# Gate products of an attention branch, moved between the items of its banded attention

## The chip, the cores and the metric

The kernel runs on one core of a Trainium2 chip. Its engines work side by side, each in the order of its own queue, and wait for one another by semaphores: TensorE (matrix products, transposes), VectorE and ScalarE (elementwise work, exponentials, copies out of PSUM), GpSimd and SyncE (which here issue DMAs). The metric is the device time of one execution in microseconds.

## The reference, cut to what matters

The kernel computes two transformer blocks over 512 tokens of width 1024. The change lies in the second block, in the attention branch of its hybrid mixer:

```python
# h: (1, 512, 1024); 16 query heads of 64, 4 key/value heads; window of 128 tokens to each side
q, k = rotary_2(q, pos), rotary_2(k, pos)
scores = einsum('bnqhrd,bnkhd->bnhrqk', q_blocks, k_band) * 64 ** -0.5    # blocks of 128 queries
scores = where(valid, scores, -inf)                  # up to three blocks of 128 keys
probs = softmax(concatenate([scores, sink], -1))[..., :-1]
attn = einsum('bnhrqk,bnkhd->bnqhrd', probs, v_band) # -> (512, 1024)
branch_attn = attn @ w_branch_attn                   # 1024 x 1024
g_ssd, g_attn = split(sigmoid(h @ w_gates))          # each 1024 wide
out = (g_ssd * branch_ssd + g_attn * branch_attn) @ w_mix_out
```

So the gate `h @ w_gates` needs only `h`, which stands long before the attention, and the branch product needs the attention's whole result.

## The kernel before, in words

All activations lie transposed in SBUF, as slots of 128 features by 512 tokens. Slots have numbers; `BIG` begins at 16, `RES` at 60, `TMP` at 68. A linear layer of width 1024 is eight *products*: each makes 128 output features, reads one *unit* of weights (128 x 1024, 512 KB) and sums over eight blocks. In every block a product splits both factors in a high and a low part and issues three kinds of matmul (high by high, high by low, low by high) in two halves of 256 tokens: 6 matmuls a block, 48 a product (`product_tile`). The sums go to two PSUM banks, `acc[0]` and `acc[1]`, taken in turn.

The units come in a fixed order through a ring of four slots. SyncE loads a unit once `lo_done` shows its slot's last raw content as split; ScalarE makes the high half (`split_hi`, line 282), which waits for the load and, by `units_used`, for the product that used the slot before; VectorE subtracts it to get the low half (`split_lo`, line 288), which waits for ScalarE's `hi_done`. The calls of the two stand in the stages' code, so a split has a fixed place in each engine's queue.

The order of all work is the order of the code: each engine has a list of stages, and within the attention a loop over *items*. An item is one pair f of query heads (eight pairs, one for each slot of 128 features) and one block qt of 128 queries: item = 4 f + qt, 32 in all. An item has two key blocks where qt is 0 or 3, and three where it is 1 or 2. For an item

- TensorE makes the scores of both heads (`scores`, line 1670) into one of two pairs of PSUM banks, two items ahead;
- VectorE adds the band and takes the minimum (`masked`, line 1755), with small operations on the row statistics;
- ScalarE takes the exponential (`softmax`, line 1714);
- VectorE forms the reciprocal and scales (`combine`, line 1775);
- TensorE transposes the probabilities (`turn`, line 1681), and ScalarE copies them to SBUF (`turned`, line 1727);
- when the four items of a pair are done, TensorE multiplies with the values (`values`, line 1691, one chunk of four beside each item of the next pair), and ScalarE and VectorE split the result (`result`, lines 1733 and 1779).

In round `it` of its loop TensorE issues scores(it+2), turn(it) and a chunk of values; ScalarE softmax(it), turned(it-1); VectorE masked(it), combine(it-1). After the attention, `gated_pe` issues for each of eight output tiles a gate product and a branch product (line 307); ScalarE takes the sigmoid of the first (line 1547), VectorE multiplies by the second and adds to the mix (lines 1568 and 1570). Then the mixing splits the sum (lines 1802 and 1808) and multiplies it by its weights.

Of the kernel before, what the change touches and what calls it, by code (L numbers as in the profile page):

```python
# [18 lines left out]
F32 = mybir.dt.float32  # L19
F32R = mybir.dt.float32r  # L20
ALU = mybir.AluOpType
# [141 lines left out]
def build(nc, dram, out):  # L163
    ctx = ExitStack()
    with ctx:
# [1368 lines left out]
        def gated_act(act, stage, first, blocks):  # L1534
            if not first:
                act.wait_ge(ev("s_pv"), 2 * CH * (SSD_TILES + 1))
            per = 1 + len(blocks)

            def body(i):
                for j in range(4):  # L1540
                    u, t = Units(UB[stage] + per * j, i, 4 * per), Tiles(TB[stage] + 2 * j, i, 8)
                    tile_done(act, u)
                    if 4 * i + j >= 2:
                        evacuated(act, t + (-3))
                        if first:
                            act.wait_ge(ev("mixed"), 4 * i + j - 1)
# [7 lines left out]
        def gated_dve(dve, stage, first, blocks):  # L1554
            per = 1 + len(blocks)

            def body(i):
                for j in range(4):
                    u, t = Units(UB[stage] + per * j, i, 4 * per), Tiles(TB[stage] + 2 * j, i, 8)
                    n = 8 * first + 4 * i + j  # L1560
# [6 lines left out]
                    if first:  # L1567
                        dve.tensor_tensor(g, g, acc[(t + 1).bank][:], ALU.mult).then_inc(acc_free[(t + 1).bank], 1)
                        evacuated(dve, t + 1)
                        dve.tensor_tensor(m, m, g, ALU.add).then_inc(ev("mixed"), 1)  # L1570
                    else:
                        dve.tensor_tensor(m, g, acc[(t + 1).bank][:], ALU.mult).then_inc(acc_free[(t + 1).bank], 1)
# [5 lines left out]
        WQ, WK, WV, WOH, WOL, W_SOFT = BIG, BIG + 8, BIG + 10, BIG + 12, BIG + 20, BIG + 28  # L1578
# [72 lines left out]
        def w_turned(f, b):  # L1651
            return RES + 8 * (f % 2) + 4 * b

        W_ITEMS = N_Q * CH

        def win_pe(pe):
# [27 lines left out]
            def values(f, c):  # L1684
                pe.wait_ge(ev("w_wt"), nth("w_wt", 8 * (f + 1)))
                if f >= 2 and c == 0:
                    pe.wait_ge(ev("wo_lo"), nth("wo_lo", f - 1))
                for b in range(2):
                    lo, hi = P * max(0, c - 1), P * min(CH, c + 2)
                    v = A[:, WV + f // 4, c * P + 64 * b:c * P + 64 * b + 64]  # L1690
                    mm = pe.matmul(acc[f % 2][64 * b:64 * b + 64, lo:hi], v, A[:, w_turned(f, b) + c, lo:hi],
                                   start=(c == 0), stop=(c == 3), skip_group_check=True)
                if c == 3:
                    mm.then_inc(ev("w_o"), 1)
            scores(0)
            scores(1)
            for it in range(W_ITEMS + CH):
                if it + 2 < W_ITEMS:
                    scores(it + 2)
                if it < W_ITEMS:  # L1700
                    turn(it)
                if it >= CH:
                    values(it // CH - 1, it % CH)

        def win_act(act):
# [13 lines left out]
            def turned(it):  # L1719
# [3 lines left out]
                if qt == 0 and f >= 2:  # L1723
                    act.wait_ge(ev("w_o"), nth("w_o", f - 1))
                for b in range(2):
                    t = w_turned(f, b) + first
# [4 lines left out]
            def result(f):  # L1731
                act.wait_ge(ev("w_o"), nth("w_o", f + 1))
                act.activation(AR[:, WOH + f], acc[f % 2][:], ACT.Copy).then_inc(ev("wo_hi"), 1)
            for it in range(W_ITEMS + 6):
# [4 lines left out]
                if it >= 9 and it % CH == 1:  # L1739
                    result(it // CH - 2)  # L1740
# [3 lines left out]
        def win_dve(dve):  # L1744
# [32 lines left out]
            def result(f):  # L1777
                dve.wait_ge(ev("wo_hi"), nth("wo_hi", f + 1))
                dve.tensor_tensor(AR[:, WOL + f], acc[f % 2][:], AR[:, WOH + f].bitcast(F32),
                                  ALU.subtract).then_inc(ev("wo_lo"), 1)  # L1780
            for it in range(W_ITEMS + 7):
# [4 lines left out]
                if it >= 10 and it % CH == 2:  # L1786
                    result(it // CH - 2)
# [557 lines left out]
```

## Time and profile before

| | us |
|---|---|
| median of 3 timed runs | 2873.45 |
| lowest, highest | 2872.85, 2886.37 |
| the profiled execution | 2865.89 |
| its span, first to last instruction | 2864.2 |
| TensorE busy, matmuls | 2687.2 (94%) |
| VectorE busy | 1449.7 (51%) |
| ScalarE busy | 1313.3 (46%) |
| mean granted clock of TensorE | 0.977 |

The profile is one execution. Busy time counts an instruction from start to end; matmuls are pipelined, so their busy times overlap and a busy TensorE may still have room. PEld is TensorE's weight load. In the rows of a timeline the first number is the start, the second the time from the start of the first to the end of the last of the instructions merged in it; brackets give the idle time ahead of it and who ended that. A float32 matmul of the scores or values is recorded as two. The granted clock is a share of the full 2.4 GHz.

### The profile page before, as it was taken

Reading aid. Unit: us, or ns where it says so; the run is one execution under the profiler, and the core shown is the slowest. Engines: PE = TensorE matmul, PEld = TensorE weight load, DVE = VectorE, ACT = ScalarE, POOL = GpSimd, SP = SyncE. Lnnn points to the kernel's source line nnn. Section 1 sums busy time; section 2 is a strip of 40 time slices with the busy share of each in tenths; the row PEclk is TensorE's granted clock in tenths of the full one; section 3 lists DMA queues with packets and bytes.
Section 4 is the critical chain, followed back from the end, with each engine's and each line's share of the span. In section 5 each row is a group of like instructions: output and inputs, shape, how many; then the busy total and the mean of one; then the engine's idle time right before and its main releaser. Section 6 shows DMA issues by size and latency. Waiting matters only on the chain.

```text
span 2864.2 us, 52690 instructions
## 1 busy us (share of the span) xinstructions
PE 2687.2 (94%) x20858; PEld 2433.2 (85%) x20858; DVE 1449.7 (51%) x2488; ACT 1313.3 (46%) x2055; POOL 81.7 (3%) x155
## 2 busy tenths in 40 slices
PE   7998999999998799999889999999989988999998
PEld 7985789999895579999777777699849987899998
DVE  3233466653425656664467778722583444433333
ACT  3335355542326545552438788722672345333322
POOL 0000000000000000000001211100000000000000
PEclk9999999999999999999989999999999999999999
DMA  7310122233321022223225554432203223222232
GB/s 180 120 66 0 59 71 98 96 103 104 104 95 37 15 67 95 98 98 105 83 84 169 173 187 154 154 107 89 81 1 128 87 81 103 67 95 97 97 104 71
DMA packets 74017, 273.96 MB, mean 96 GB/s; under 512 B 9610, under 2 KB 9642, under 8 KB 73504
## 3 DMA queue, kind: packets, MB, share of 16 engines
q1 hardware_dynamic: 60816, 217.42, 22.4%
q0 software_dynamic: 13072, 54.69, 6.2%
q8 instruction: 96, 1.57, 0.2%
q14 instruction: 33, 0.27, 0.0%
HBM read 264.93 MB, written 7.14 MB: 95 GB/s over the span
## 4 chain that ended last, share of the span: by engine, by line
PE 84%; DVE 8%; ACT 4%; DMA 2%; issue 2%; POOL 0%; DVEq 0%; SPq 0%; ACTq 0%; POOLq 0%
PE acc L307 72%; PE ps L1316 2%; PE ps L1318 2%; PE ps L633 1%; DMA w_raw<-in_stream 1%; PE ps L348 1%; DVE big L1755 1%; DVE res_tmp L1132 1%; DVE big L1050 1%; DMA res_tmp<-scratch_rows 1%; DVE res_tmp L390 1%; PE acc L647 1%; PE ps L622 1%; DVE x_split L401 0%; PE ps L1325 0%
## 5 line engine op out<-in xcount | busy, mean ns | idle before, releaser
L307 PE MATMUL acc<-x_split,w_hi 128*128 128x256 f32 x8352 | 1311.5, 280 | 37.7 <-DVE x_split L401 13.7
L307 PEld LDWEIGHTS acc<-x_split,w_hi 128*128 128x128 f32 x8352 | 1119.7, 190 | 48.7 <-issue 35.2
L307 PE MATMUL acc<-x_split,w_lo 128*128 128x256 f32 x4176 | 821.9, 278 | 0.0
L288 DVE TENSOR_TENSOR w_lo<-w_raw,w_hi 128x1024 fp32r<-128x1024 f32 x405 | 493.4, 1222 | 633.9 <-ACT w_hi L282 633.9
L282 ACT ACTIVATE w_hi<-w_raw 128x1024 fp32r<-128x1024 f32 x405 | 425.3, 1055 | 601.1 <-PE acc L307 582.7
L307 PE MATMUL acc<-big_r,w_hi 128*128 128x256 f32 x4160 | 655.5, 279 | 12.2 <-DVE big_r L1128 4.5
L307 PEld LDWEIGHTS acc<-x_split,w_lo 128*128 128x128 f32 x4176 | 636.8, 190 | 0.0
L307 PEld LDWEIGHTS acc<-big_r,w_hi 128*128 128x128 f32 x4160 | 561.9, 189 | 14.9 <-issue 8.5
L307 PE MATMUL acc<-big_r,w_lo 128*128 128x256 f32 x2080 | 419.8, 278 | 0.0
L307 PEld LDWEIGHTS acc<-big_r,w_lo 128*128 128x128 f32 x2080 | 321.6, 189 | 0.0
L1426 ACT ACTIVATE res_tmp<-res_tmp 128x512 f32<-128x512 f32 (+3 forms) x256 | 122.7, 552 | 14.7 <-DVE res_tmp L1449 13.2
L772 ACT ACTIVATE res_tmp<-acc,par 128x512 f32<-128x512 f32 x88 | 68.2, 775 | 115.9 <-PE acc L307 115.6
L795 DVE SCALAR_TENSOR_TENSOR res_tmp<-acc,par,res_tmp 128x511 f32<-128x511 f32 x88 | 65.9, 748 | 99.2 <-ACT res_tmp L772 99.2
L1454 DVE TENSOR_TENSOR res_tmp<-res_tmp 128x640 f32<-128x640 f32 x128 | 102.2, 819 | 13.3 <-ACT res_tmp L1426 13.3
L1316 PE MATMUL ps<-res_tmp,big 128*64 128x512 f32 (+3 forms) x256 | 87.0, 445 | 6.6 <-DVE res_tmp L1454 6.6
L1189 DVE SCALAR_TENSOR_TENSOR big<-acc,par,big 128x510 f32<-128x510 f32 (+3 forms) x96 | 71.9, 749 | 35.4 <-ACT big L1179 24.4
L1318 PE MATMUL ps<-res_tmp,big 128*64 128x128 f32 (+3 forms) x256 | 85.0, 434 | 0.0
L1297 POOL DMA_DIRECT2D res_tmp<-scratch_rows x128 | 68.7, 536 | 301.6 <-PE ps L1318 216.6
L899 ACT ACTIVATE big<-acc 128x512 f32 x32 | 19.1, 597 | 116.5 <-PE acc L307 116.5
L798 DVE SCALAR_TENSOR_TENSOR res_tmp<-acc,par,res_tmp 128x510 f32<-128x510 f32 x88 | 65.9, 749 | 12.8 <-DVE res_tmp L795 0.3
L1318 PEld LDWEIGHTS ps<-res_tmp,big 128*64 128x64 f32 x256 | 34.6, 138 | 34.2 <-issue 27.0
L777 ACT ACTIVATE res_tmp<-res_tmp 128x512 f32<-128x512 f32 x44 | 27.9, 634 | 63.7 <-DVE small L803 63.7
(253 smaller groups left out, 2106.8 us busy)
## 6 DMA issues: line engine op xcount, KB each, us to landing
w_raw<-in_stream SPq DMA_DIRECT2D x405, 512.0 KB, 3.2
res_tmp<-scratch_rows POOLq DMA_DIRECT2D x128, 320.0 KB, 6.8
scratch_bias<-res_tmp POOLq DMA_DIRECT2D x1, 2560.0 KB, 54.8
res_tmp<-in_x SPq DMA_DIRECT2D x2, 1024.0 KB, 7.5
res_tmp<-scratch_bias POOLq DMA_DIRECT2D x8, 256.0 KB, 4.0
scratch_x<-res_tmp POOLq DMA_DIRECT2D x1, 2048.0 KB, 6.6
res_tmp<-scratch_x POOLq DMA_DIRECT2D x1, 2048.0 KB, 8.6
out<-res_tmp SPq DMA_DIRECT2D x8, 256.0 KB, 2.2
```

Source lines behind the costliest of these rows:

```text
L282: act.activation(w_hi[:, u.slot], w_raw[:, u.slot], ACT.Copy).then_inc(hi_done, 1)
L288: dve.tensor_tensor(w_lo[:, u.slot], w_raw[:, u.slot], w_hi[:, u.slot].bitcast(F32), ALU.subtract).then_inc(lo_done, 1)
L307: mm = pe.matmul(a[:, h], w, AR[:, x + k, h], start=(k == 0 and w is wh and x == hi and h.start == 0), stop=(k == total - 1 and w is wl), ...
L772: act.activation(x, acc[t.bank][:], ACT.Identity, bias=col(f"cb{f}", tile), scale=col(f"cw{f}", tile + 88)).then_inc(ev("conv_now"), 1)
L795: dve.scalar_tensor_tensor(x[:, 1:S], a[:, 0:S - 1], col(f"cw{f}", tile + 44), x[:, 1:S], ALU.mult, ALU.add).then_inc(ev("conv_tap1"), 1)
L798: dve.scalar_tensor_tensor(x[:, 2:S], a[:, 0:S - 2], col(f"cw{f}", tile), x[:, 2:S], ALU.mult, ALU.add).then_inc(acc_free[t.bank], 1)
L1189: ins = dve.scalar_tensor_tensor(o, i, col("cw2", m + 24 * j), o, ALU.mult, ALU.add)
L1297: pool.dma_start(part(b, c), src).then_inc(ev(f"s_row_in{b}{c}"), 16)
L1316: pe.matmul(o[:, c * P:S], x, rows_buf(b)[:, FORE[c]:FORE[c] + LEN[c]], start=(c == 0), stop=False, skip_group_check=True)
L1318: mm = pe.matmul(o[:, 0:LENB[c]], x, rows_buf(b)[:, BACK[c]:BACK[c] + LENB[c]], start=False, stop=(c == 3), skip_group_check=True)
L1426: ins = act.activation(x, x, ACT.Exp, bias=tab[:, 0, c, ds(head, 1)])
L1454: dve.tensor_tensor(w, w, cb, ALU.mult).then_inc(ev("s_w"), 1)
```

## The change

The eight gate products leave the stage after the attention and become parts inside it. In items 0, 1 and 2 of each pair f, blocks 0 to 2, 3 to 5 and 6 to 7 of gate product f stand between scores and turn. In its round 4 f + 3 ScalarE copies the finished gate sum to a slot (`gate`), without the sigmoid, and makes the high half of the unit four further on; in its own round 4 f + 3 VectorE makes the low half. The gate sums keep one of the two `acc` banks and the values the other, so the values are made in one lump in the first item of the next pair, and each result must be split before the next values start. The turned probabilities have one set of slots where they had two; the results lie where the queries were (`WOH` at `BIG`), the gates where the results were, and the mixing's halves move likewise. After the attention eight branch products run with `linear_pe`; ScalarE takes the sigmoids ahead of them, and VectorE multiplies, splits a unit and adds. The weight stream is put in the new order.

```diff
--- before
+++ after
-    ("br_attn", 16, (8,)), ("mix_out", 8, (8,)), ("xq", 8, (8,)), ("xkv", 16, (8,)),
+    ("g_attn", 16, None), ("br_attn", 8, (8,)), ("mix_out", 8, (8,)), ("xq", 8, (8,)), ("xkv", 16, (8,)),
-UNITS = {"br_ssd": 24}
+UNITS = {"br_ssd": 24, "g_attn": 8}
...
+        def product_part(pe, u, t, hi, lo, first, last):
+            if first == 0:
+                pe.wait_ge(acc_free[t.bank], t.in_bank + 1)
+                pe.wait_ge(lo_done, u.count + 1)
+            a = acc[t.bank]
+            for k in range(first, last):
+                wh = w_hi[:, u.slot, k * P:(k + 1) * P]
+                wl = w_lo[:, u.slot, k * P:(k + 1) * P]
+                for w, x in ((wh, hi), (wh, lo), (wl, hi)):
+                    for at in range(0, S, HALF):
+                        mm = pe.matmul(a[:, at:at + HALF], w, AR[:, x + k, at:at + HALF],
+                                       start=(k == 0 and w is wh and x == hi and at == 0),
+                                       stop=(k == BLK - 1 and w is wl), skip_group_check=True)
+            if last == BLK:
+                mm.then_inc(units_used, 1)
...
-        WQ, WK, WV, WOH, WOL, W_SOFT = BIG, BIG + 8, BIG + 10, BIG + 12, BIG + 20, BIG + 28
+        WQ, WK, WV, WOH, GATE, WOL, W_SOFT = BIG, BIG + 8, BIG + 10, BIG, BIG + 12, BIG + 20, BIG + 28
...
-        def w_turned(f, b):
-            return RES + 8 * (f % 2) + 4 * b
+        def w_turned(b):
+            return RES + 4 * b
...
+        def gate_tile(j):
+            return Units(UB["g_attn"] + j), Tiles(TB["g_attn"] + 2 * j)
+        W_OUT = Tiles(TB["g_attn"] + 1).bank
+        GATE_BLOCKS = ((0, 3), (3, 6), (6, 8))
...
-            def values(f, c):
+            def values(f):
                 pe.wait_ge(ev("w_wt"), nth("w_wt", 8 * (f + 1)))
-                if f >= 2 and c == 0:
-                    pe.wait_ge(ev("wo_lo"), nth("wo_lo", f - 1))
-                for b in range(2):
...
+                if f >= 1:
+                    pe.wait_ge(ev("wo_lo"), nth("wo_lo", f))
+                for c in range(CH):
+                    for b in range(2):
...
             scores(0)
             scores(1)
-            for it in range(W_ITEMS + CH):
+            for it in range(W_ITEMS + 1):
+                f, qt = divmod(it, CH)
                 if it + 2 < W_ITEMS:
                     scores(it + 2)
                 if it < W_ITEMS:
+                    if qt < len(GATE_BLOCKS):
+                        product_part(pe, *gate_tile(f), XH, XL, *GATE_BLOCKS[qt])
                     turn(it)
-                if it >= CH:
-                    values(it // CH - 1, it % CH)
+                if qt == 0 and f >= 1:
+                    values(f - 1)
...
-                if qt == 0 and f >= 2:
-                    act.wait_ge(ev("w_o"), nth("w_o", f - 1))
+                if qt == 0 and f >= 1:
+                    act.wait_ge(ev("w_o"), nth("w_o", f))
...
+            def gate(j):
+                u, t = gate_tile(j)
+                tile_done(act, u)
+                act.activation(A[:, GATE + j], acc[t.bank][:], ACT.Copy).then_inc(acc_free[t.bank], 1)
+                split_hi(act, u + RING)
+            for it in range(W_ITEMS + 3):
                 if it < W_ITEMS:
                     softmax(it)
                 if 1 <= it <= W_ITEMS:
                     turned(it - 1)
-                if it >= 9 and it % CH == 1:
-                    result(it // CH - 2)
+                if it < W_ITEMS and it % CH == 3:
+                    gate(it // CH)
+                if it >= 6 and it % CH == 2:
+                    result(it // CH - 1)
...
-            for it in range(W_ITEMS + 7):
+            for it in range(W_ITEMS + 4):
                 if it < W_ITEMS:
                     masked(it)
                 if 1 <= it <= W_ITEMS:
                     combine(it - 1)
-                if it >= 10 and it % CH == 2:
-                    result(it // CH - 2)
+                if it < W_ITEMS and it % CH == 3:
+                    split_lo(dve, gate_tile(it // CH)[0] + RING)
+                if it >= 7 and it % CH == 3:
+                    result(it // CH - 1)
+            dve.wait_ge(ev("wo_lo"), nth("wo_lo", N_Q))
+            dve.memset(small[:, 43:44], 0.0).then_inc(acc_free[W_OUT], N_Q)
...
         def br_attn_pe(pe):
-            pe.wait_ge(ev("wo_lo"), nth("wo_lo", N_Q))
-            gated_pe(pe, "br_attn", WOH, WOL, (8,), ("wo_lo", nth("wo_lo", 0)))
+            linear_pe(pe, "br_attn", WOH, WOL, ready=("wo_lo", nth("wo_lo", 0)))
+        def br_attn_act(act):
+            for j in range(KD):
+                act.activation(A[:, GATE + j], A[:, GATE + j], ACT.Sigmoid).then_inc(ev("gate"), 1)
+                split_hi(act, Units(UB["br_attn"] + j + RING))
+        def br_attn_dve(dve):
+            for j in range(KD):
+                u, t = Units(UB["br_attn"] + j), Tiles(TB["br_attn"] + j)
+                g, m = A[:, GATE + j], A[:, MIX + j]
+                dve.wait_ge(ev("gate"), j + 1)
+                tile_done(dve, u)
+                dve.tensor_tensor(g, g, acc[t.bank][:], ALU.mult).then_inc(acc_free[t.bank], 1)
+                split_lo(dve, u + RING)
+                evacuated(dve, t)
+                dve.tensor_tensor(m, m, g, ALU.add).then_inc(ev("mixed"), 1)
...
-        MH, ML = BIG, BIG + 8
+        MH, ML = BIG + 12, BIG
...
-        with_gates(g_attn, x["w_branch_attn_2"][0][heads], (8,)),
+        unit_stack(g_attn, (8,)), unit_stack(x["w_branch_attn_2"][0][heads], (8,)),
```

VectorE's queue from the last scaling of item 6 on (pair 1), before: the masking of item 8 (line 1755, recorded as ISA) and the combining of item 7 (1769 to 1775) follow.

```order
L1775 TENSOR_SCALAR big<-big,small 128x384
L1755 ISA big,small<-ps,big 128x256 [waits d_t,d_s]
L1755 ISA small 128x1
L1755 ISA big,small<-ps,big 128x256
L1755 ISA small 128x1
L1760 TENSOR_TENSOR small<-small 128x2 [waits d_max]
L1764 TENSOR_TENSOR small<-par,small 128x2 [waits w_neg]
L1769 TENSOR_TENSOR small<-small 128x2 [waits w_exp]
L1771 RECIPROCAL small<-small 128x2 [waits d_coef]
L1775 TENSOR_SCALAR big<-big,small 128x256 [waits d_recip]
```

VectorE's queue at the same place, after (scaling 1802, split 288, result 1806, masking 1782, combining 1796 to 1802):

```order
L1802 TENSOR_SCALAR big<-big,small 128x384
L288 TENSOR_TENSOR w_lo<-w_raw,w_hi 128x1024 [waits w_hi_done]
L1806 TENSOR_TENSOR big_r<-acc,big_r 128x512 [waits y_hi]
L1782 ISA big,small<-ps,big 128x256 [waits d_t,d_s]
L1782 ISA small 128x1
L1782 ISA big,small<-ps,big 128x256
L1782 ISA small 128x1
L1787 TENSOR_TENSOR small<-small 128x2 [waits d_max]
L1791 TENSOR_TENSOR small<-par,small 128x2 [waits w_neg]
L1796 TENSOR_TENSOR small<-small 128x2 [waits w_exp]
L1798 RECIPROCAL small<-small 128x2 [waits d_coef]
L1802 TENSOR_SCALAR big<-big,small 128x256 [waits d_recip]
```

Between the scaling of item 4 f + 2 and the masking of item 4 f + 4 there now stands the split of a weight unit, which waits for ScalarE's `w_hi_done`, and behind it the result's low half, which before stood a round earlier; the combining of item 4 f + 3 comes last.

TensorE's queue at items 6 and 7, before (transposes 1681, values 1691, scores 1670):

```order
L1670 MATMUL ps<-big 128x256 [waits d_max]
L1670 MATMUL ps<-big 128x256
L1681 MATMUL ps<-const,big 128x128 [waits d_wt,w_p]
L1681 MATMUL ps<-const,big 128x128 x5
L1691 MATMUL acc<-res_tmp,big 64x384 [waits d_wt]
L1691 MATMUL acc<-res_tmp,big 64x384
L1670 MATMUL ps<-big 128x384 [waits d_max]
L1670 MATMUL ps<-big 128x384
L1681 MATMUL ps<-const,big 128x128 [waits d_wt,w_p]
L1681 MATMUL ps<-const,big 128x128 x3
L1691 MATMUL acc<-res_tmp,big 64x256 [waits d_wt]
L1691 MATMUL acc<-res_tmp,big 64x256
```

TensorE's queue at items 6, 7 and 8, after (gate part 302, transposes 1697, scores 1686):

```order
L302 MATMUL acc<-x_split,w_hi 128x256 x4
L302 MATMUL acc<-x_split,w_lo 128x256 x2
L1697 MATMUL ps<-const,big 128x128 [waits d_wt,w_p]
L1697 MATMUL ps<-const,big 128x128 x5
L1686 MATMUL ps<-big 128x384 [waits d_max]
L1686 MATMUL ps<-big 128x384
L1697 MATMUL ps<-const,big 128x128 [waits d_wt,w_p]
L1697 MATMUL ps<-const,big 128x128 x3
L1686 MATMUL ps<-big 128x384 [waits d_max]
L1686 MATMUL ps<-big 128x384
L302 MATMUL acc<-x_split,w_hi 128x256 [waits w_lo_done,acc_free1]
L302 MATMUL acc<-x_split,w_hi 128x256 x3
```

The values are gone from here, a gate part's last rows stand ahead of item 6's transposes and the next pair's first gate part behind the scores; between the transposes of items 6 and 7 only one group of scores is left.

## Rows read from the trace of the kernel before

**Rows 1.** page, section 4, the chain that ended last, by engine
```profile
PE 84%; DVE 8%; ACT 4%; DMA 2%; issue 2%; POOL 0%; DVEq 0%; SPq 0%; ACTq 0%; POOLq 0%
```

**Rows 2.** windows: length, PE, PEld, DVE, ACT, POOL, clock, DMA, GB/s
```profile
2062.00:2082.00 20.00, 15.88 (x82) 8.39 (x78) 16.63 (x81) 15.55 (x58) 0.00 (x0) 0.83 0.04 16
...
2102.00:2122.00 20.00, 17.20 (x106) 8.21 (x104) 17.85 (x82) 16.49 (x59) 0.00 (x0) 1.00 0.00 1
```

**Rows 3.** waits of 2058:2148: who waits, for whom, us, times, longest
```profile
PEld ps L1681 <- DVE big L1775: 30.2, 32, 2.4
...
DVE big L1755 <- PE ps L1670: 5.9, 10, 1.0
```

**Rows 4.** line 1733, 2103:2137: count, ns min/median/max, first and last start
```profile
L1733 ACT ACTIVATE big_r<-acc x4: 605/606/607, 2105.8 to 2136.1; 128x512 fp32r<-128x512 f32 x4
```

**Rows 5.** timeline, TensorE's products: start us, us, engine, line, operation
```profile
2147.14 0.74 PE L307 MATMUL acc<-x_split,w_hi 128*128 128x256 f32 x4 [1.42 <-DVE big_r L1779]
...
2237.46 0.40 PE L307 MATMUL acc<-big_r,w_lo 128*128 128x256 f32 x2
```

**Rows 6.** timeline, TensorE inside the attention
```profile
2104.58 0.66 PE L1681 MATMUL ps<-const,big 128*128 128x128 f32 x4 [0.45 <-DVE big L1775]
...
2105.16 0.65 PE L1691 MATMUL acc<-res_tmp,big 128*64 128x256 f32 x4
...
2105.75 0.70 PE L1670 MATMUL ps<-big 64*128 64x256 f32 x4
...
2109.71 0.87 PE L1681 MATMUL ps<-const,big 128*128 128x128 f32 x6 [0.43 <-DVE big L1775]
...
2110.51 0.87 PE L1691 MATMUL acc<-res_tmp,big 128*64 128x384 f32 x4
...
2111.31 0.92 PE L1670 MATMUL ps<-big 64*128 64x384 f32 x4
```

**Rows 7.** timeline, TensorE at the attention's end, last pair's values
```profile
2143.34 2.37 PE L1691 MATMUL acc<-res_tmp,big 128*64 128x256 f32 x16 [0.17 <-ACT res_tmp L1727]
```

**Rows 8.** timeline, ScalarE inside the attention
```profile
2107.89 0.87 ACT L1727 ACTIVATE res_tmp<-ps 128x384 f32<-128x384 f32 x2 [0.20 <-PE ps L1681]
...
2108.64 0.51 ACT L1714 ACTIVATE big<-big,small 128x256 f32<-128x256 f32 x1
...
2110.62 0.87 ACT L1727 ACTIVATE res_tmp<-ps 128x384 f32<-128x384 f32 x2 [0.80 <-PE ps L1681]
```

**Rows 9.** timeline, ScalarE at a gate product's end
```profile
2153.09 0.60 ACT L1547 ACTIVATE res_tmp<-acc 128x512 f32<-128x512 f32 x1 [5.44 <-PE acc L307]
2153.59 1.05 ACT L282 ACTIVATE w_hi<-w_raw 128x1024 fp32r<-128x1024 f32 x1
```

**Rows 10.** timeline, VectorE ahead of the mixing: a split and its successor
```profile
2239.29 1.22 DVE L288 TENSOR_TENSOR w_lo<-w_raw,w_hi 128x1024 fp32r<-128x1024 f32 x1
...
2240.43 1.89 DVE L1808 TENSOR_TENSOR big_r<-big,big_r 128x512 fp32r<-128x512 f32 x3
```

**Rows 11.** timeline, VectorE inside the attention
```profile
2106.84 0.68 DVE L1779 TENSOR_TENSOR big_r<-acc,big_r 128x512 fp32r<-128x512 f32 x1
...
2107.44 0.41 DVE L1755 CUSTOM_DVE_ANT_0 big<-ps,big 128x256 f32<-128x256 f32 x1
...
2108.90 0.75 DVE L1775 TENSOR_SCALAR big<-big,small 128x384 f32<-128x384 f32 x2
```

**Rows 12.** timeline, TensorE at turn(0)
```profile
2064.14 0.33 PE L1681 MATMUL ps<-const,big 128*128 128x128 f32 x1 [1.75 <-DVE big L1775]
```

**Rows 13.** windows of an earlier stage, columns as in rows 2
```profile
224.00:228.00 4.00, 0.40 (x3) 0.19 (x1) 1.26 (x1) 3.90 (x5) 0.00 (x0) 0.78 0.00 0
228.00:232.00 4.00, 2.78 (x4) 1.45 (x5) 1.13 (x5) 2.40 (x2) 0.00 (x0) 0.50 0.00 0
```

**Rows 14.** timeline, TensorE at the mixing's first and sixth block
```profile
2241.26 1.20 PE L307 MATMUL acc<-big_r,w_hi 128*128 128x256 f32 x4 [3.40 <-DVE big_r L1808]
...
2247.43 0.62 PE L307 MATMUL acc<-big_r,w_hi 128*128 128x256 f32 x4
```

More of the change, by code:

```diff
@@ L1532, in gated_pe, with gated_act @@
                 product_tile(pe, u + 1, t + 1, hi, lo, blocks, ready=None if j else ready)
-        def gated_act(act, stage, first, blocks):
-            if not first:
-                act.wait_ge(ev("s_pv"), 2 * CH * (SSD_TILES + 1))
+        def gated_act(act, stage, blocks):
+            act.wait_ge(ev("s_pv"), 2 * CH * (SSD_TILES + 1))
             per = 1 + len(blocks)
@@ L1552, in gated_act, with gated_dve @@
                 body(i)
-        def gated_dve(dve, stage, first, blocks):
+        def gated_dve(dve, stage, blocks):
             per = 1 + len(blocks)
@@ L1566, in body @@
                     g = A[:, TMP + j % 2]
[L1567 to L1572, printed above, removed]
+                    dve.tensor_tensor(m, g, acc[(t + 1).bank][:], ALU.mult).then_inc(acc_free[(t + 1).bank], 1)
                     split_lo(dve, u + (per - 1 + RING))
@@ L1682, in turn @@
                 mm.then_inc(ev("w_t"), 1)
-            def values(f, c):
+            def values(f):
                 pe.wait_ge(ev("w_wt"), nth("w_wt", 8 * (f + 1)))
-                if f >= 2 and c == 0:
-                    pe.wait_ge(ev("wo_lo"), nth("wo_lo", f - 1))
-                for b in range(2):
[L1689 to L1694, printed above, removed]
+                if f >= 1:
+                    pe.wait_ge(ev("wo_lo"), nth("wo_lo", f))
+                for c in range(CH):
+                    for b in range(2):
+                        lo, hi = P * max(0, c - 1), P * min(CH, c + 2)
+                        v = A[:, WV + f // 4, c * P + 64 * b:c * P + 64 * b + 64]
+                        mm = pe.matmul(acc[W_OUT][64 * b:64 * b + 64, lo:hi], v, A[:, w_turned(b) + c, lo:hi],
+                                       start=(c == 0), stop=(c == 3), skip_group_check=True)
+                mm.then_inc(ev("w_o"), 1)
             scores(0)
             scores(1)
-            for it in range(W_ITEMS + CH):
+            for it in range(W_ITEMS + 1):
+                f, qt = divmod(it, CH)
                 if it + 2 < W_ITEMS:
@@ L1722, in turned @@
                 act.wait_ge(ev("w_t"), nth("w_t", it + 1))
[L1723 to L1724 removed]
+                if qt == 0 and f >= 1:
+                    act.wait_ge(ev("w_o"), nth("w_o", f))
                 for b in range(2):
[L1726 removed]
+                    t = w_turned(b) + first
                     act.activation(A[:, t:t + n, qt * P:(qt + 1) * P],
@@ L1732, in result @@
                 act.wait_ge(ev("w_o"), nth("w_o", f + 1))
-                act.activation(AR[:, WOH + f], acc[f % 2][:], ACT.Copy).then_inc(ev("wo_hi"), 1)
-            for it in range(W_ITEMS + 6):
+                act.activation(AR[:, WOH + f], acc[W_OUT][:], ACT.Copy).then_inc(ev("wo_hi"), 1)
+            def gate(j):
[4 more added lines that the diff above has]
+            for it in range(W_ITEMS + 3):
                 if it < W_ITEMS:
```

13 lines of the change are left out of this document (5 added, 8 removed).

## The prediction

> **What bounds the kernel now.** I read the page first. Its chain of waits gives TensorE 84% of the span and VectorE 8% [rows 1]: nearly everywhere the end moves only when TensorE does. Then I cut the attention branch into windows [rows 2]. The banded attention is the exception: in 20 us of it TensorE is marked busy for 17.2, but VectorE for 17.9 and ScalarE for 16.5. Marked busy is not issue time, since matmuls overlap; the weight loads are busy for 8.2 only. The waits of the stretch name the bound [rows 3]: the loads of the transposes wait 30.2 us in 32 waits for VectorE's last scaling (line 1775), while VectorE waits for scores only 5.9 us. So VectorE's in-order queue sets the pace. One head pair f is four items, 4f to 4f+3, and ScalarE's result copies, one a pair, are 30.3 us apart over three pairs [rows 4]: 10.1 us a pair, 81 us for eight, with some 3 us of free issue time of TensorE in each.
>
> **What is moved.** Before, 16 products follow the attention, from the first matmul at 2147.14 to the end of the last at 2237.86 [rows 5]: 90.7 / 16 = 5.67 us a product, 0.71 a block of its eight. Eight of them, the gates, leave: 45.4 us gone. They return inside the attention as 3, 3 and 2 blocks (2.13, 2.13, 1.42 us) ahead of the transposes of items 0, 1 and 2 of each pair. They are the same matmuls, so the gain can only be idle time that they fill.
>
> **TensorE's part of a pair after.** From the start of turn(4f+3) to the end of turn(4f+6), in queue order, each by the interval to its successor [rows 6]: four transposes 0.58, scores of 384 columns 0.80 (as the values of that width), gate 2.13, four transposes 0.58, the values now in one lump 2.37 [rows 7], scores of 256 columns 0.59 (as the values of that width), gate 2.13, six transposes 0.80, scores 0.59, gate 1.42, and the last six transposes 0.87 to their end. That is 12.86; three change-overs, put at 0.1 each (estimate), give 13.2 us. In this part the data are there in time: from one turn's end ScalarE needs about 0.04 + 0.75 + 0.60 + 1.2 = 2.6 us for its copies and the next two exps, TensorE 2.8 and more for the scores, gate and turn beside them.
>
> **The wait that is added.** At each fourth item VectorE meets the split of a weight unit (line 288), which waits for ScalarE's high half of it. ScalarE makes that only in gate(f), behind the turned copies of item 4f+2, and these wait for TensorE's turn(4f+2). Queued behind VectorE's split are the result's low half, the masking of item 4f+4 and the combining of item 4f+3, and for this last one TensorE's turn(4f+3) waits. So once a pair a serial chain runs from the end of turn(4f+2):
> - ScalarE: hand-over 0.04 and two turned copies 0.75 [rows 8]; gate copy 0.50 and high half 1.05 [rows 9]; hand-over 0.03;
> - VectorE: split 1.14, from its start to its successor's [rows 10]; result 0.60, masking and small operations 1.46 (2107.44 to 2108.90), two scalings of 256 columns about 0.62 (0.75 for 384) [rows 11]; hand-over 0.04.
> Sum 6.23 us. TensorE has one score group (0.80) to do in it and idles 5.4; the next scores stand behind turn(4f+3) in its queue. The period is 13.2 + 6.2 = 19.4 us a pair against 10.1: three engines take turns where gaps should be filled.
>
> **The sum.** turn(0) started at 2064.14, after 1.75 us of idle time [rows 12]; the first gate part of 2.13 fits there but for 0.4, so about 2064.6. Pair 0 has no values and no result: 0.58 + 0.59 + 2.13 + 0.80 + 0.59 + 1.42 + 0.87 + 0.3 = 7.3, and a chain of 5.6, so turn(3) at 2077.5. Seven periods are 135.8, less 0.95 as the last chain has no masking: turn(31) at 2212.3. Then its transposes 0.66, hand-over and copies 0.8, the last values 2.37: 2216.1. The products start at once, as seven of the eight results are long split and the last follows while the first seven blocks run (before, TensorE idled 1.4 us for it [rows 5]). Eight products, 45.4: 2261.5 against 2237.9, +23.6.
> Mixing then begins with low halves that wait on VectorE. Its split of a weight unit now stands ahead of the last addition instead of behind it, and meets ScalarE's copy: I put that at +0.4, between 0 and the addition's 0.6. Costed at nothing: eight multiplications, additions and splits, 2.6 us of VectorE within each 5.67 us product, and the sigmoids with their one table load, made ahead of them; without that cover it is the last tile's 0.7 at most. The residual's reload starts when attention ends, as before, and is wanted over 40 us later. Weight loads: one unit in 19 us, where the DMA share was 0.00 [rows 2]. The memset of one column runs while TensorE multiplies.
>
> **The clock.** After TensorE idles its granted clock falls to 0.50, the 1.2 GHz level [rows 13]. At the mixing it idled 3.40 us and then did five blocks in 6.17 us (2241.26 to 2247.43) instead of 3.55: 2.6 lost [rows 14]. The new stall of 5.4 us is longer, comes every pair, and has transposes at its edges. Bounds per pair: 0 (the attention's window at 2102 read 1.00 though full of small gaps [rows 2]) and 2.6. I take 1.9, near the row of the mixing, and less than it because part of the slow spell lies in the idle time itself. Eight times: +15, ends 0 and 21.
> The Trainium skill (TensorE: Matmul & The Clock Gate, HAM oscillation) describes a loop whose wait in every turn throttles the next burst; by that rule the term is near its upper end. Against it stands Perfetto Trace Analysis, Optimization Strategy, of the same skill: interleaving regimes with different busiest engines may gain. By that rule the saturated case below would come.
>
> Total 23.6 + 0.4 + 15 = +39 us. The profiled execution took 2865.89 (span 2864.2), so 2905 beside it. It lies 7.6 below the median of the three timed runs; against that median the forecast is 2873.45 + 39 = 2912.
>
> **Rivals.**
> - The stall comes, the clock stays at 1.00: +24, 2897. For it: the window at 2102 kept 1.00 with much idle issue time [rows 2]. Against: its gaps were short, 30.2 / 32 = 0.9 us on average.
> - Saturated, the hidden wait: VectorE's split finds its half ready. A pair is 13.2 + 0.8 = 14.0 us, so 8 x 3.9 = +31, less 45.4 and the 1.4 of the tail: -16, so 2858, faster. For it: VectorE's busy 17.9 of 20 us leave room for a split in 14 us a pair. Against: ScalarE's gate copy would have to run before turn(4f+2) ends, and its queue forbids that.
> - Short stall: the chain is 1.25 us shorter or more, because masking and combining start sooner than the rows show, and the clock stays: 24 - 8 x 1.25 = +14 or less, say 2882. Nothing in the trace speaks for it but the overlap of operations that intervals hide.
>
> **Chances.** Stall with slow clock 0.66, stall at full clock 0.21, short stall 0.06, saturated 0.07. A measurement here tells about 0.5% (14 us) from no change. So slower 0.87, same 0.06, faster 0.07. The range goes from the full-clock case, with 9 us off for change-overs and chain, 2888, to 2928: the clock's upper end (+6), 0.5 us more a pair (+4), and the spread of the runs.
>
> **What would show it.** In the profile after: result copies 19.4 to 21.5 us apart; TensorE idle about 5.4 us before every fourth item's transposes, until VectorE's scaling; VectorE idle over 3 us before each of eight splits, until ScalarE's high half; a granted clock between 0.5 and 1 in parts of the attention; the branch's first product near 2216 to 2231, with no wait ahead of it. Copies 14 us apart, or splits that wait for nothing, would prove the chain wrong; a clock of 1.00 throughout, the last term.

## The result, and the profile after

The changed kernel takes 2920.26 us (median of four runs, 2906.25 to 2923.70), the kernel before 2873.15 us beside it: a ratio of 1.0163, 95% interval 1.0104 to 1.0222. It is slower by about 47 us; the interval reaches from 30 to 64 us. The profiled execution took 2920.61 us, 54.7 more than the one of before.

The page's chain of waits looks as before [rows 1]; one share has moved from VectorE to ScalarE:

```profile
PE 84%; DVE 7%; ACT 5%; DMA 2%; issue 2%; POOL 0%; ACTq 0%; DVEq 0%; SPq 0%; POOLq 0%
```

The waits between 2058 and 2230 tell more (who waits, for whom, us in total, times, longest). The loads of the transposes waited for VectorE's scaling in 32 waits of at most 2.4 us [rows 3]; now there are eight, of up to 6.0. Ahead of all stands a wait that was not there, VectorE for ScalarE's high halves. Its line also counts two waits outside the items. The last line, ScalarE's turned copies waiting for the values, comes with the single set of turned slots; late_split below keeps it (18.5 us in 7 waits). The four lines:

```profile
DVE w_lo L288 <- ACT w_hi L282: 49.3, 10, 5.6
PEld ps L1697 <- DVE big L1802: 47.2, 8, 6.0
PE ps L1697 <- DVE big L1802: 42.7, 8, 5.5
ACT res_tmp L1746 <- PE acc L1708: 40.0, 7, 6.5
```

One such stall, in the timeline of all engines (start, length, engine, line; in brackets the idle time ahead and who ended it). Transposes are line 1697, scores 1686, turned copies 1746, gate copy 1757, halves 282 and 288, result 1806, masking 1782, scaling 1802:

```profile
2138.72 0.82 PE L1697 MATMUL ps<-const,big 128*128 128x128 f32 x6
...
2139.47 0.92 PE L1686 MATMUL ps<-big 64*128 64x384 f32 x4
2139.58 0.87 ACT L1746 ACTIVATE res_tmp<-ps 128x384 f32<-128x384 f32 x2 [0.44 <-PE ps L1697]
2140.34 0.60 ACT L1757 ACTIVATE big<-acc 128x512 f32<-128x512 f32 x1
2140.81 1.07 ACT L282 ACTIVATE w_hi<-w_raw 128x1024 fp32r<-128x1024 f32 x1
2141.91 1.23 DVE L288 TENSOR_TENSOR w_lo<-w_raw,w_hi 128x1024 fp32r<-128x1024 f32 x1 [5.56 <-ACT w_hi L282]
2143.06 0.68 DVE L1806 TENSOR_TENSOR big_r<-acc,big_r 128x512 fp32r<-128x512 f32 x1
2143.66 0.41 DVE L1782 CUSTOM_DVE_ANT_0 big<-ps,big 128x256 f32<-128x256 f32 x1
...
2145.12 0.61 DVE L1802 TENSOR_SCALAR big<-big,small 128x256 f32<-128x256 f32 x2
...
2145.79 1.12 PE L1697 MATMUL ps<-const,big 128*128 128x128 f32 x4 [5.41 <-DVE big L1802]
```

The six transposes end at 2139.54, the next four start at 2145.79: 6.25 us, in which ScalarE and VectorE work one after the other and TensorE makes one group of scores. All six stalls from 2103.57 to 2210.08 are 5.40 or 5.41 us long. VectorE had idled 5.56 us before its split. The last four transposes take 1.12 us where they took 0.66 [rows 6]: they run at the low clock. The windows around the stall before it (length, PE, PEld, DVE, ACT, POOL, clock, DMA, GB/s) show the clock fall and return:

```profile
2116.00:2120.00 4.00, 3.48 (x26) 2.37 (x22) 0.00 (x0) 3.56 (x12) 0.00 (x0) 1.00 0.00 0
2120.00:2124.00 4.00, 0.00 (x0) 0.00 (x0) 2.90 (x9) 1.23 (x3) 0.00 (x0) 0.73 0.15 32
2124.00:2128.00 4.00, 3.12 (x10) 1.72 (x11) 3.28 (x14) 2.87 (x12) 0.00 (x0) 0.50 0.25 99
2128.00:2132.00 4.00, 4.00 (x32) 3.33 (x33) 1.98 (x10) 0.00 (x0) 0.00 (x0) 0.91 0.02 4
```

Behind the attention stand the first branch product, which starts with no wait, and the mixing's first block:

```profile
2235.15 0.72 PE L324 MATMUL acc<-big_r,w_hi 128*128 128x256 f32 x4
...
2282.70 1.20 PE L324 MATMUL acc<-big_r,w_hi 128*128 128x256 f32 x4 [3.76 <-DVE big_r L1855]
```

From here on the profiled executions are compared by stretches of TensorE's timeline, since the kernel outside is the same code. "Attention" goes from the first scores to the first product behind them, "branch" on to the mixing's first block. The clock is the mean granted one over the attention. Timed ratios and ranges leave out executions in the slow state, more than 1.5% above the fastest of the same kernel.

| kernel | first scores | first product | mixing | attention | branch | clock | timed ratio to before |
|---|---|---|---|---|---|---|---|
| before | 2059.8 | 2147.1 | 2241.3 | 87.3 | 181.5 | 0.96 | 1 |
| changed | 2064.1 | 2235.2 | 2282.7 | 171.1 | 218.6 | 0.84 | 1.0163 (1.0104 to 1.0222) |
| late_split | 2063.2 | 2178.8 | 2226.4 | 115.6 | 163.2 | 1.00 | 0.9957 (0.9918 to 0.9997) |
| gate_first | 2050.4 | 2215.2 | 2263.0 | 164.8 | 212.6 | 0.84 | 1.0155 (1.0066 to 1.0243) |
| filler | 2050.5 | 2204.1 | 2251.6 | 153.6 | 201.1 | 1.00 | 1.0112 (1.0048 to 1.0176) |
| thin_gates | 2077.8 | 2221.5 | 2269.1 | 143.7 | 191.3 | 0.79 | one execution, 2891.0 us |
| one_later | 2063.8 | 2187.3 | 2234.8 | 123.5 | 171.0 | 1.00 | 0.9961 (0.9925 to 0.9997) |
| gate_first_filler | 2058.2 | 2202.1 | 2249.7 | 143.9 | 191.5 | 1.00 | 1.0044 (1.0007 to 1.0081) |
| even_gates | 2055.4 | 2167.7 | 2214.9 | 112.3 | 159.4 | 1.00 | 0.9892 (0.9853 to 0.9931) |
| late_split_b | 2082.4 | 2199.6 | 2247.1 | 117.2 | 164.7 | 0.99 | 0.9928 (0.9898 to 0.9959) |

Of the 54.7 us between the two profiled executions 218.6 - 181.5 = 37.1 lie in the branch; the attention takes 83.8 more and what lies behind it, up to the mixing, 46.7 less. The other 17.6 us, 4.3 ahead of the branch and 13.3 behind, lie in code that is the same in both kernels. The last section shows where most of the 13.3 are; the 4.3 were not followed up.

### The profile page after: what moved, and what is told of

The parts are those of the page before. It is cut to its first block, busy times and chain, and to the rows that moved or that the text cites. A ratio compares the mean times of both kernels' runs of the same rounds, so it can differ in the third digit from the quotient of the medians.

```text
span 2918.9 us, 52699 instructions
## 1 busy us (share of the span) xinstructions
PE 2713.1 (93%) x20858; PEld 2459.3 (84%) x20858; DVE 1450.3 (50%) x2489; ACT 1316.8 (45%) x2063; POOL 82.0 (3%) x155
## 4 chain that ended last, share of the span: by engine, by line
PE 84%; DVE 7%; ACT 5%; DMA 2%; issue 2%; POOL 0%; ACTq 0%; DVEq 0%; SPq 0%; POOLq 0%
PE acc L324 69%; PE acc L302 2%; PE ps L1333 2%; PE ps L1335 2%; PE ps L650 1%; DMA w_raw<-in_stream 1%; PE ps L365 1%; DMA res_tmp<-scratch_rows 1%; PE ps L1697 1%; ACT w_hi L282 1%; PE ps L1686 1%; PE acc L1708 1%; DVE big L1067 1%; DVE res_tmp L1149 1%; PE ps L639 1%
## 5 line engine op out<-in xcount | busy, mean ns | idle before, releaser
L324 PE MATMUL acc<-x_split,w_hi 128*128 128x256 f32 x8096 | 1280.1, 281 | 37.6 <-DVE x_split L418 13.8
L324 PEld LDWEIGHTS acc<-x_split,w_hi 128*128 128x128 f32 x8096 | 1093.4, 190 | 48.3 <-issue 35.0
L324 PE MATMUL acc<-x_split,w_lo 128*128 128x256 f32 x4048 | 800.6, 280 | 0.0
L324 PEld LDWEIGHTS acc<-x_split,w_lo 128*128 128x128 f32 x4048 | 619.4, 190 | 0.0
L789 ACT ACTIVATE res_tmp<-acc,par 128x512 f32<-128x512 f32 x88 | 68.3, 776 | 115.9 <-PE acc L324 115.6
L1206 DVE SCALAR_TENSOR_TENSOR big<-acc,par,big 128x510 f32<-128x510 f32 (+3 forms) x96 | 71.9, 749 | 37.1 <-ACT big L1196 26.1
L1697 PE MATMUL ps<-const,big 128*128 128x128 f32 x160 | 26.8, 305 | 42.7 <-DVE big L1802 42.7
## 6 DMA issues: line engine op xcount, KB each, us to landing
scratch_bias<-res_tmp POOLq DMA_DIRECT2D x1, 2560.0 KB, 55.5
```

What stands on the lines that cost most here:

```text
L324: mm = pe.matmul(a[:, h], w, AR[:, x + k, h], start=(k == 0 and w is wh and x == hi and h.start == 0), stop=(k == total - 1 and w is wl), ...
L789: act.activation(x, acc[t.bank][:], ACT.Identity, bias=col(f"cb{f}", tile), scale=col(f"cw{f}", tile + 88)).then_inc(ev("conv_now"), 1)
L1206: ins = dve.scalar_tensor_tensor(o, i, col("cw2", m + 24 * j), o, ALU.mult, ALU.add)
```

## The experiments

Theory: once a pair a chain runs through ScalarE's and VectorE's in-order queues; TensorE waits for it, and in the wait it loses its clock. The rivals: TensorE has too much work in the attention, or the values' single buffer sets the pace.

### late_split: the split two rounds later

```diff
-                if it < W_ITEMS and it % CH == 3:
-                    split_lo(dve, gate_tile(it // CH)[0] + RING)
+                if it > CH and it % CH == 1:
+                    split_lo(dve, gate_tile(it // CH - 1)[0] + RING)
```

> One edit to the changed kernel: VectorE's split of the weight unit stands two rounds later, behind the combining of item 4f+4 instead of ahead of the masking of item 4f+4. Nothing else moves. Theory (the serial chain through VectorE's queue costs 6.2 us a pair, and the slow clock follows from it): the split finds its high half ready, TensorE idles less than 1 us at turn(4f+3), the granted clock stays near 1.00, a pair takes about 14 us, and the stretch from the first scores to the branch's first product falls from 171.1 to about 114 us. Time about 2920 - 57 = 2863, some 10 to 20 us under the kernel before. Rival (TensorE has simply too much work, or the lump of values with its single buffer sets the pace): the stretch stays above 150 us and the time above 2895.

The attention takes 115.6 us instead of 171.1, with the same instructions, against about 114 expected. The timeline around the fourth item of a pair:

```profile
2102.97 0.92 PE L1686 MATMUL ps<-big 64*128 64x384 f32 x4
...
2104.31 1.07 ACT L282 ACTIVATE w_hi<-w_raw 128x1024 fp32r<-128x1024 f32 x1
2104.35 0.66 PE L1697 MATMUL ps<-const,big 128*128 128x128 f32 x4 [0.47 <-DVE big L1802]
...
2107.41 1.22 DVE L288 TENSOR_TENSOR w_lo<-w_raw,w_hi 128x1024 fp32r<-128x1024 f32 x1
...
2118.57 0.66 PE L1697 MATMUL ps<-const,big 128*128 128x128 f32 x4 [0.47 <-DVE big L1802]
```

ScalarE makes its half as before, but the split takes its place at 2107.41 without a wait. The stall of 5.4 us has become 0.47, and a pair takes 14.22 us (2104.35 to 2118.57). Both rivals fall: the amount of work and the values' buffer are as in the changed kernel. The place of one instruction in VectorE's queue cost 55.5 us. The timed ratio, 0.9957 (0.9918 to 0.9997), puts late_split only just under the kernel before.

### filler: the stall filled with matmuls that compute nothing

```diff
                         product_part(pe, *gate_tile(f), XH, XL, *GATE_BLOCKS[qt])
+                    else:
+                        pe.wait_ge(ev("w_wt"), nth("w_wt", 2 * it))
+                        for _ in range(32):
+                            pe.matmul(ps[:, 4, 0:HALF], AR[:, XH, 0:P], AR[:, XH + 1, 0:HALF], start=True, stop=True)
                     turn(it)
```

> The changed kernel with 32 extra float32r matmuls of 256 columns on TensorE in every fourth item, behind the scores and the turned copies' wait, into the PSUM bank that the next transposes overwrite. They fill 3.8 us of the 5.4 us stall and compute nothing that is used. Theory (the stall also costs clock): the stall's chain stays 6.25 us, but the granted clock stays near 1.00 in the attention and TensorE's part of a pair takes 13.0 us instead of 14.7: the stretch 171 - 13 = 158 us, time about 2907. Rival (the clock falls for another reason, or its fall costs nothing): stretch 171 us or more, since at the slow clock 32 fillers need 6.8 us and would even delay the transposes by 1.5 us a pair, +12.

Attention 153.6 us at a clock of 1.00, 17.5 less than in the changed kernel. I had expected 158, 13 less: the clock cost more than I took it for. One pair:

```profile
2100.89 4.09 PE L1723 MATMUL ps<-x_split 128*128 128x256 f32 x32
2106.18 0.66 PE L1697 MATMUL ps<-const,big 128*128 128x128 f32 x4 [1.21 <-DVE big L1806]
...
2118.28 0.82 PE L1697 MATMUL ps<-const,big 128*128 128x128 f32 x6
2119.03 0.92 PE L1686 MATMUL ps<-big 64*128 64x384 f32 x4
2120.06 4.10 PE L1723 MATMUL ps<-x_split 128*128 128x256 f32 x32
```

TensorE's part of the pair, 2106.18 to 2119.10, takes 12.92 us and the chain 6.25, so 19.17 us a pair. The changed kernel's mean was 21.44 (turn(4f+3) at 2081.45 and, six pairs on, at 2210.08): the clock costs 2.27 us a pair. More work on TensorE made the attention shorter, which no reading by busy time would have it do. The timed ratios of the two kernels, 1.0112 and 1.0163, point the same way, but their intervals overlap.

### gate_first: ScalarE's gate copy ahead of the turned copies

```diff
+                if it < W_ITEMS and it % CH == 3:
+                    gate(it // CH)
                 if 1 <= it <= W_ITEMS:
                     turned(it - 1)
-                if it < W_ITEMS and it % CH == 3:
-                    gate(it // CH)
```

> One edit to the changed kernel: in round 4f+3 ScalarE's gate copy and high half stand ahead of the turned copies of item 4f+2, not behind them. Theory: the chain loses the turned copies and what of gate copy and high half runs beside TensorE's last transposes. From the end of turn(4f+2) the high half ends after about 0.8 us instead of 2.4, so the chain is 4.7 instead of 6.25 us, 8 x 1.55 = 12 us less: the stretch about 158 us, time about 2908, with the clock still falling in each pair. Rival (the chain does not begin with ScalarE's high half): no change, 171 us and 2920, or worse by 8 x 0.7 as the turned copies come later.

The chain did shorten, to 4.91 us (transposes end 2102.62, next start 2107.53), against 4.7 expected. But the attention takes 164.8 us, not 158: half of the gain is missing (6.3 us instead of 12).

```profile
2107.53 1.11 PE L1697 MATMUL ps<-const,big 128*128 128x128 f32 x4 [4.06 <-DVE big L1802]
...
2108.58 1.65 PE L1686 MATMUL ps<-big 64*128 64x384 f32 x4
...
2110.16 1.22 PE L302 MATMUL acc<-x_split,w_hi 128*128 128x256 f32 x4
...
2111.61 1.05 PE L302 MATMUL acc<-x_split,w_hi 128*128 128x256 f32 x4
```

The slow spell reaches through the second gate block: 1.05 us where a block's four high matmuls take 0.62 at the full clock. It does so behind each of the first seven stalls; the eighth has no gate part behind it. In the changed kernel the same block takes between 0.62 and 1.05 us, here behind the stalls at 2124.88 and 2166.55:

```profile
2128.84 0.63 PE L302 MATMUL acc<-x_split,w_hi 128*128 128x256 f32 x4
...
2170.62 1.05 PE L302 MATMUL acc<-x_split,w_hi 128*128 128x256 f32 x4
```

The next run tests whether the clock took the missing gain.

### gate_first_filler: both edits

The edit is gate_first's with filler's, 20 matmuls in place of 32.

> gate_first with 20 extra float32r matmuls in every fourth item on TensorE, which compute nothing that is used. gate_first shortened the chain from the end of turn(4f+2) to turn(4f+3) from 6.25 to 4.91 us, but a pair took 20.5 us and the stretch 164.8 instead of the expected 158. Theory (the missing gain went to the clock: with a shorter idle time more of the slow spell falls on work): with the clock kept, a pair takes 12.9 + 4.9 = 17.8 us and the stretch is 153.6 - 8 x 1.34 = 143 us. Rival (the later turned copies cost the missing gain): the stretch is 148 us or more with the clock at 1.00.

Attention 143.9 us at a clock of 1.00, against 143 expected and 148 or more by the rival. With the clock kept, gate_first's order is worth 153.6 - 143.9 = 9.7 us; without, 6.3. So 3.4 of the missing 5.7 us went to the clock; another 8 x 0.21 = 1.7 are the chain, 4.91 us instead of 4.7. The clock costs 164.8 - 143.9 = 20.9 us in gate_first and 17.5 in the changed kernel: shortening the stall from 5.40 to 4.06 us gave none of the clock's cost back.

### thin_gates: nearly all gate matmuls left out

```diff
-                for w, x in ((wh, hi), (wh, lo), (wl, hi)):
+                if k % 3 == 0:
                     for at in range(0, S, HALF):
-                        mm = pe.matmul(a[:, at:at + HALF], w, AR[:, x + k, at:at + HALF],
+                        mm = pe.matmul(a[:, at:at + HALF], wh, AR[:, hi + k, at:at + HALF],
```

> The changed kernel with nearly all gate matmuls left out: of each gate product only 6 of 48 matmuls are issued, so the gates are not the reference's. All waits, copies and splits stay. Theory (serial chain): TensorE's part of a pair loses 5.0 us, but the wait of 5 to 6 us before turn(4f+3) stays, so a pair takes some 14 to 15.5 us and the stretch about 123 us (118 to 128), far above the 87.4 us of the kernel before that had no gates there either. Rival (too much work on TensorE is the cause): the stretch falls to about 90 us.

Attention 143.7 us: well above the expected 123, and further still from the rival's 90. Two pairs' fourth items and what lies between:

```profile
2148.16 1.12 PE L1697 MATMUL ps<-const,big 128*128 128x128 f32 x4 [5.46 <-DVE big L1802]
...
2158.19 0.87 PE L1697 MATMUL ps<-const,big 128*128 128x128 f32 x6 [0.46 <-DVE big L1802]
2159.00 0.92 PE L1686 MATMUL ps<-big 64*128 64x384 f32 x4
2165.38 1.11 PE L1697 MATMUL ps<-const,big 128*128 128x128 f32 x4 [5.46 <-DVE big L1802]
```

The stall is 5.46 us with gates of 6 matmuls and 5.41 with gates of 48, and the chain is 6.3 us (2159.06 to 2165.38). So the stall is not TensorE's work. The miss is in TensorE's part: 10.9 us instead of 8.0. I had left out the slow spell (the clock's mean is 0.79), and with little work between them VectorE's usual waits return (0.46). The kernel has 42 of 48 gate matmuls less and still needs 56 us more in the attention than before had without any.

### one_later: the split one round later

```diff
-                if it > CH and it % CH == 1:
+                if it >= CH and it % CH == 0:
```

(against late_split)

> The changed kernel with VectorE's split one round later only: directly behind the combining of item 4f+3, ahead of the masking of item 4f+5. VectorE still waits there for ScalarE's high half, for about 1.2 us a pair. Theory (what costs is not VectorE's wait but that the combining of item 4f+3 is queued behind it): turn(4f+3) is released as in late_split, TensorE idles about 0.5 us there, the masking that comes later is covered, the clock stays at 1.00, and the stretch is 114 to 118 us against 115.6 in late_split. Rival (any wait of VectorE for the high half costs its length and the split's): the wait of 1.2 and the split of 1.1 us return, the stretch is 116 + 8 x 2.3 = 134 us.

Neither: 123.5 us, eight above late_split and ten below the rival's. The first half of the theory holds, turn(4f+3) is released after 0.47 us. The second, that the later masking is covered, does not:

```profile
2107.35 0.66 PE L1697 MATMUL ps<-const,big 128*128 128x128 f32 x4 [0.47 <-DVE big L1802]
...
2108.40 1.23 DVE L288 TENSOR_TENSOR w_lo<-w_raw,w_hi 128x1024 fp32r<-128x1024 f32 x1 [1.11 <-ACT w_hi L282]
...
2109.55 0.55 DVE L1782 CUSTOM_DVE_ANT_0 big<-ps,big 128x384 f32<-128x384 f32 x1
...
2111.28 0.62 DVE L1802 TENSOR_SCALAR big<-big,small 128x256 f32<-128x256 f32 x2
...
2111.95 0.66 PE L1697 MATMUL ps<-const,big 128*128 128x128 f32 x4 [0.85 <-DVE big L1802]
```

VectorE waits 1.11 us and splits for 1.15; behind these stand the masking of item 4f+5 and the combining of item 4f+4, for which the transposes of item 4f+4 wait 0.85 us. TensorE's scores and a gate part of 2.1 us hide the rest. So 2.26 us in VectorE's queue cost TensorE 0.85 us here: the delay, less the work that TensorE still had in front of the place where it waits.

### even_gates and late_split_b: how far the layout goes

```diff
-        GATE_BLOCKS = ((0, 3), (3, 6), (6, 8))
+        GATE_BLOCKS = ((0, 2), (2, 4), (4, 6), (6, 8))
...
+                if it >= CH and it % CH == 0:
+                    gate(it // CH - 1)
                 if 1 <= it <= W_ITEMS:
                     turned(it - 1)
-                if it < W_ITEMS and it % CH == 3:
-                    gate(it // CH)
...
-                split_lo(dve, u + RING)
                 evacuated(dve, t)
                 dve.tensor_tensor(m, m, g, ALU.add).then_inc(ev("mixed"), 1)
+                split_lo(dve, u + RING)
```

(against late_split)

> late_split with two gate blocks in each of the four items in place of 3, 3, 2 and 0, ScalarE's gate copy and high half one round later and ahead of the turned copies, and in the branch products VectorE's addition ahead of its split again. Theory: the last idle time of TensorE inside a pair (0.47 us at turn(4f+3)) is filled, 8 x 0.47 = 3.8 us: the stretch about 112 us, and the mixing's first block waits 3.4 instead of 3.76 us. Time 4 us under late_split's. Rival: the next gate product waits for its PSUM bank, which ScalarE frees only behind the exponentials of item 4f+4; then a pair takes 0.5 to 1 us more than 14.2 and the stretch is 118 to 122 us.

> late_split once more beside even_gates, for a closer interval against the kernel before: branch from the first scores to the mixing's first block 163.2 us against 181.5 before, so 18 us or 0.64% faster in each profiled execution; timed ratio 0.992 to 0.998. If the gain in the stretch were given back elsewhere, the ratio would lie at 1.00.

In even_gates TensorE idles nowhere inside a pair, here the fourth item and the start of the next:

```profile
2107.44 0.92 PE L1686 MATMUL ps<-big 64*128 64x384 f32 x4
2108.29 0.72 PE L302 MATMUL acc<-x_split,w_hi 128*128 128x256 f32 x4
...
2109.76 0.60 PE L1697 MATMUL ps<-const,big 128*128 128x128 f32 x4
2110.29 0.92 PE L1686 MATMUL ps<-big 64*128 64x384 f32 x4
2111.14 0.72 PE L302 MATMUL acc<-x_split,w_hi 128*128 128x256 f32 x4
```

The bank is free in time. Two blocks stand where the idle time was, the attention takes 112.3 us, and the mixing's first block waits 3.41 us (2211.44 to 2214.85). The branch is 159.4 us against 181.5: the layout and the interleaving are worth 22 us. The timed ratio is 0.9892 (0.9853 to 0.9931), median 2844.5: faster than the kernel before by about 1.1%, with the whole interval below 1, and the lowest ratio of all. late_split's second run gave 0.9928 (0.9898 to 0.9959), inside the expected 0.992 to 0.998; the two intervals overlap, so even_gates' lead over late_split stands in the stretches (112.3 us against 115.6 and 117.2) and is not shown by the timed runs. For even_gates the ratio is larger than the 0.8% that its branch explains; the rest I ascribe to the spread shown below, without proof.

## Why the prediction came out right, point by point

**The chain.** Forecast 6.23 us from turn(4f+2) to turn(4f+3), with 5.4 us of idle TensorE. Measured 6.25 and 5.40 to 5.41. Read off the order of two queues and the intervals of before, and shown as the cause by late_split.

**TensorE's part of a pair.** Forecast 13.2 us at the full clock, measured 12.92 in filler. The blocks took 0.68 us in place of 0.71, and eight of them make 0.24 of the difference.

**The clock.** Forecast 1.9 us a pair and 15 in all, ends 0 and 21; measured 2.27 a pair and 17.5 in all. The mechanism is shown (filler), the size was some 15% low: a term that was set by choice between 0 and the 2.6 of the mixing's row. The single pairs lie between 1.6 and 3.0 us, so ScalarE's result copies are 20.8 to 22.1 us apart, partly beyond the 19.4 to 21.5 of the prediction. The Trainium skill (TensorE: Matmul & The Clock Gate, HAM oscillation) describes a loop that is throttled anew in every turn. The trace agrees: the transposes behind all seven stalls from 2103.57 on take 1.11 or 1.12 us, where they take 0.66 at the full clock, and the mean granted clock of the whole attention is 0.84.

**The sum.** Forecast, from the first scores to the first product: 2216.1 - 2059.8 + 15 = 171.3 us; measured 171.1. That it comes so close is luck, since errors cancelled: 2.7 us too much at the full clock (153.6 instead of 156.3), 2.5 too little for the clock.

**The products behind.** Forecast 5.67 us each, measured (2278.94 - 2235.15) / 8 = 5.47. The 5.67 had been taken from a stretch where TensorE ran 4% slower at the same granted clock. This makes 1.6 of the 1.9 us by which the branch's forecast, +39, was high: 37.1 was measured.

**The hand-over to the mixing.** Forecast +0.4, measured 3.76 against 3.40 [rows 14]: +0.36. even_gates takes it back, 3.41.

**Costed at nothing.** The branch's first product had no wait in front of it, the sigmoids and the reload show in no wait of TensorE.

**The total.** Forecast +39 and 2912 us; measured +47 and 2920, inside the range. In the branch the sum was 1.9 us off. What the profiled executions differ by beyond it lies in code that the change does not touch; the timed difference of 47 us, 30 to 64 by its interval, does not exclude the branch's 37. That rest I could not have forecast, but the range left room for it.

**The saturated rival.** Its forecast was 14.0 us a pair and 2858 us. late_split is that case: 14.22 us and 2854.6 to 2856.9. The Trainium skill (Perfetto Trace Analysis, Optimization Strategy) says that a kernel whose most-contended engine changes over time may gain by interleaving those regimes. The runs agree once no queue carries a wait at the wrong place: the branch takes 159.4 us in even_gates, 181.5 before and 218.6 in the changed kernel.

## What to carry to other kernels

When work of one engine is moved into another stage, its side work (copies, splits, conversions) goes into the queues of the other engines, and there its place counts for more than its length: 1.1 us of VectorE behind a late producer cost 55 us in eight rounds, two rounds later no wait of TensorE shows it. Before running, ask of each moved instruction what it waits for, what is queued behind it, and who waits for that; put it where its input has long been done and what follows it has slack. A stall of TensorE is dearer than its length where the clock falls in it (5.4 us of stall and 2.2 of clock here), and shortening it without closing it may return less than it saves.

## What the runs showed of the hardware

**Two speeds at one granted clock.** TensorE works at two rates at a granted clock of 1.00. Two windows of 100 us, full of product matmuls of the same code in both kernels; first in the kernel before (the count behind x in the first bracket is that of TensorE's matmuls):

```profile
1880.00:1980.00 100.00, 100.00 (x852) 100.00 (x850) 25.31 (x24) 21.99 (x24) 0.00 (x0) 1.00 0.28 96
2700.00:2800.00 100.00, 100.00 (x885) 100.00 (x884) 34.87 (x40) 28.48 (x32) 0.00 (x0) 1.00 0.30 101
```

And the same windows in the changed kernel:

```profile
1880.00:1980.00 100.00, 100.00 (x885) 100.00 (x884) 26.20 (x24) 22.04 (x25) 0.00 (x0) 1.00 0.30 101
2700.00:2800.00 100.00, 100.00 (x852) 100.00 (x851) 34.39 (x44) 31.89 (x37) 0.00 (x0) 1.00 0.28 95
```

852 matmuls stand against 885, 4% apart: before has the slower window early, the changed kernel late. A block takes about 0.71 us at one rate and 0.68 at the other. In windows of 50 us that hold nothing but product matmuls the counts are 426 or 427 at one rate and 443 or 444 at the other. The changed kernel has the lower count in all of them from 2550 to 2850, some 12 us by the counts, which is most of the 13.3 us behind the branch. None of the eight profiled executions of its variants, nor before, is slow between 2550 and 2800, so the change is not the cause.

A spell lasts from some 50 us to a few hundred. Two full windows or more lie at the slow rate ahead of the attention in six of the ten executions, one in two, none in gate_first and filler. The code up to the first scores is the same in all. gate_first and filler reach them at 2050.4 and 2050.5 us, thin_gates and late_split_b, with ten slow windows each, at 2077.8 and 2082.4; ten windows cost some 19 us by the counts. late_split, the same kernel as late_split_b, has four and reaches them at 2063.2. DMA traffic differs only as the rate does (95 and 96 against 101 GB/s). The timed runs of before spread over 40 us (2850 to 2890), and I take the spells for most of that, without proof; what starts them stays open. A duration that is bound by TensorE and read from one profiled execution carries this 4%.

**The cost of a slow spell varies where the length of the stall does not.** Three stalls of the changed kernel in a row:

```profile
2145.79 1.12 PE L1697 MATMUL ps<-const,big 128*128 128x128 f32 x4 [5.41 <-DVE big L1802]
...
2166.55 1.11 PE L1697 MATMUL ps<-const,big 128*128 128x128 f32 x4 [5.41 <-DVE big L1802]
...
2188.68 1.12 PE L1697 MATMUL ps<-const,big 128*128 128x128 f32 x4 [5.41 <-DVE big L1802]
```

The pairs between them take 20.76 and 22.13 us, at mean granted clocks of 0.91 and 0.81. With the clock kept (filler) every pair takes 19.15 to 19.17, so the slow clock cost 1.6 us in one and 3.0 in the next. In gate_first, with stalls of 4.06 to 4.10 us, a pair takes 20.46 to 20.63 against 17.84 or 17.85 with the clock kept: 2.6 to 2.8 us each time. The means, 2.2 (17.5 / 8) and 2.6 (20.9 / 8), differ by less than the pairs of the changed kernel do among themselves. So the shorter stall was no cheaper in clock; that a shorter one costs more is not shown.
